# A gated DeltaNet layer on 8 cores: new order of the head's loads, and beta and decay projected from float32 h

**Trace summary.** One profiled execution on the slowest core, in us unless ns is written; L12 is line 12 of the kernel. 1 busy time (PEld: TensorE's weight loads), 2 busy tenths in 40 slices (PEclk: granted clock), 3 DMA queues, 4 the chain that ended last, 5 costly groups with the idle time before them and its releaser, 6 DMA issues. The chain is left out here.

```text
span 608.6 us, 10610 instructions; the slowest of 8 cores (599.0 to 608.6 us)
## 1 busy us (share of the span) xinstructions
PE 544.3 (89%) x4002; PEld 434.6 (71%) x4002; DVE 348.7 (57%) x689; ACT 301.5 (50%) x710; POOL 211.8 (35%) x261
## 2 busy tenths in 40 slices
PE   0369989999979899999999999997998999998892
PEld 0356768887758777888788878875886778876681
DVE  0335566746499855444434557558996644436674
ACT  4435666445645543545536354653544344548650
POOL 1233357566100440404146457630043140402550
PEclk9869999999989999999999999998999999999898
DMA  8991111324422453202022034343125313108961
GB/s 239 316 331 68 36 43 63 104 71 103 104 69 73 141 89 82 70 1 71 1 70 71 0 105 104 74 94 110 70 70 148 97 36 105 58 19 260 301 213 50
DMA packets 49075, 62.85 MB, mean 103 GB/s; under 512 B 28160, under 2 KB 36736, under 8 KB 48000
## 3 DMA queue, kind: packets, MB, share of 16 engines
q1 hardware_dynamic: 49024, 62.17, 35.1%
HBM read 55.34 MB, written 6.82 MB: 102 GB/s over the span
## 5 line engine op out<-in xcount | busy, mean ns | idle before, releaser
L1465 POOL TENSOR_TENSOR w_lo<-w_raw,w_hi 128x256 fp32r<-128x256 f32 x144 | 117.8, 850 | 245.8 <-ACT w_hi L822 243.5
L514 PE MATMUL bank<-h_hi,w_hi 128*128 128x512 f32 (+1 forms) x432 | 167.5, 393 | 7.0 <-ACT w_hi L822 7.0
L514 PE MATMUL bank<-h_lo,w_hi 128*128 128x512 f32 (+1 forms) x432 | 170.0, 399 | 0.0
L514 PE MATMUL bank<-h_hi,w_lo 128*128 128x512 f32 (+1 forms) x432 | 115.1, 388 | 0.0
L514 PEld LDWEIGHTS bank<-h_hi,w_hi 128*128 128x128 f32 x432 | 82.5, 191 | 27.2 <-issue 15.6
L514 PEld LDWEIGHTS bank<-h_lo,w_hi 128*128 128x128 f32 x432 | 82.6, 191 | 14.6 <-issue 3.4
L1095 DVE SCALAR_TENSOR_TENSOR cvv<-pre,cw,cvv 128x512 f32<-128x512 f32 x96 | 77.2, 804 | 24.9 <-ACT cvv L843 23.7
L514 PEld LDWEIGHTS bank<-h_hi,w_lo 128*128 128x128 f32 x432 | 74.6, 189 | 14.4 <-issue 1.0
L822 ACT ACTIVATE w_hi<-w_raw 128x1024 fp32r<-128x1024 f32 x48 | 50.7, 1056 | 51.1 <-PE bank L514 32.3
L1095 DVE SCALAR_TENSOR_TENSOR kc<-pre,cw,kc 128x512 f32<-128x512 f32 x48 | 43.8, 912 | 25.7 <-ACT kc L843 24.8
L835 ACT ACTIVATE pre<-bank 128x512 f32<-128x512 f32 x48 | 28.2, 588 | 21.7 <-PE bank L514 20.7
(11 more groups left out here) (224 smaller groups left out, 944.8 us busy)
## 6 DMA issues: line engine op xcount, KB each, us to landing
w_raw<-in_w_all SPq DMA_DIRECT2D x56, 512.0 KB, 4.2
v<-in_ada_mod SPq DMA_DIRECT2D x4, 1024.0 KB, 19.4
n_dram<-nv SPq DMA_DIRECT2D x8, 512.0 KB, 5.0
blk<-in_w_all SPq DMA_DIRECT2D x8, 512.0 KB, 7.4
nv<-in_x SPq DMA_DIRECT2D x4, 512.0 KB, 7.8
tx<-in_x SPq DMA_DIRECT2D x4, 512.0 KB, 17.3
kc<-in_ada_mod SPq DMA_DIRECT2D x2, 1024.0 KB, 19.7
t_dram<-blk SPq DMA_DIRECT2D x4, 512.0 KB, 3.2
```

What stands on the lines that cost most here:

```text
L514: i = mm(bank[n % 2][:, 0:QCOLS] if kind == "q" else bank[n % 2][:, :], w[:, t % 2, k * P:(k + 1) * P], src[:, k, cols], start=(r == 0), s ...
L1465: i = tt(w_lo[:, n % 2, j:j + 256], w_raw[:, n % 2, j:j + 256], w_hi[:, n % 2, j:j + 256].bitcast(F32), ALU.subtract)
```

**Starting point.**

- time, median of 3: 607.33 us (607.19 to 665.62)
- profiled execution, its own time: 610.46 us
- its span on the slowest core: 608.6 us (cores 599.0 to 608.6)
- busy TensorE / VectorE / ScalarE / GpSimd: 89% / 57% / 50% / 35%

**Reference program.**

```python
mod = silu(c) @ ada_w + ada_b
shift, scale, gate = split(mod, 3)
h = x * rsqrt(mean(x * x) + eps) * norm_w * (1 + scale) + shift
p = h @ w_in                      # q, k, v, z and 8 + 8 columns b, a
beta = sigmoid(b)
g = -exp(a_log) * softplus(a + dt_bias)
...                               # conv, silu, delta rule, gate, w_out
```

**Change tried.** The loads come in another order: x and the first weight tile, the beta and decay weights (twice, into the two halves of a 32-column tile), the rest of x, and only then the ada tiles. The head goes k tile by k tile, where before the first two k tiles were done for the first half of the tokens alone. Two of the x tiles are scaled on ScalarE. Beta and decay are projected from the masked float32 h by float32 products of 128 columns in four column groups, no longer from its two parts; the rows so gathered are turned by two products in place of sixteen. Of the low parts, all of the second half now go to VectorE, all of the first to GpSimd.

```diff
-LOW_DVE = range(5, 16, 2)
-        wba = sb("wba", [P, KT, 32], F32R)
+        wba = sb("wba", [P, KT, 32])
-        ba_rows = ada_buf[0][0:32, 0:SEQ]
+        ba_rows = ada_buf[0][:, 0:2 * P]
...
-        H_ORDER = [(i, half) for half in range(2) for i in range(2)]
-        H_ORDER += [(k, half) for k in range(2, KT) for half in range(2)]
+        H_ORDER = [(k, half) for k in range(KT) for half in range(2)]
 # sync engine
             for t in range(4):
                 sp.dma_start(x_t[t], x[t * P:(t + 1) * P, :]).then_inc(x_in[t], 16)
-            load_ada(0)
-            load_ada(1)
-            sp.dma_start(mod_b[:, :, :], mod_rows).then_inc(S["mod_in"], 16)
             load_tile(0)
-            sp.dma_start(wba_raw, w_ba).then_inc(S["wba_in"], 16)
+            for i in range(2):
+                sp.dma_start(wba[:, :, 16 * i:16 * i + 16], w_ba).then_inc(S["wba_in"], 16)
             for t in range(4, NCH):
                 sp.dma_start(x_t[t], x[t * P:(t + 1) * P, :]).then_inc(x_in[t], 16)
+            sp.dma_start(mod_b[:, :, :], mod_rows).then_inc(S["mod_in"], 16)
+            load_ada(0)
             sp.dma_start(valid_ch[:, :], valid.partition_broadcast(P)).then_inc(S["valid_in"], 16)
-            for d in range(2, KT):
+            for d in range(1, KT):
                 load_ada(d)
 # tensor engine: first_projection loses its beta and decay products
-                for part, src in enumerate((h_hi, h_lo)):
-                    i = mm(bank[BA_BANK[s]][0:32, :], wba[:, k, :], src[:, k, cols],
-                           start=(k == 0 and part == 0), stop=(k == KT - 1 and part == 1))
...
+            def first_ba(n):
+                k, half = H_ORDER[n]
+                pe.wait_ge(S["h_masked"], n + 1)
...
+                for q in range(NBLK):
+                    i = mm(bank[BA_BANK[half]][quads[q], 0:P], wba[:, k, :], hf[n % 4][:, q * P:(q + 1) * P],
+                           start=(k == 0), stop=(k == KT - 1))
+                i.then_inc(S["h_in_ba"], 1)
...
+            for n in range(3):
+                turn_x(n)
             sum_mod(0)
...
             turn_x(3)
+            for k in range(KT):
+                first_ba(2 * k)
+                first_ba(2 * k + 1)
+                if k + 1 < KT:
+                    sum_mod(k + 1)
+                for n in (2 * k, 2 * k + 1):
+                    if n + 4 < 2 * KT:
+                        turn_x(n + 4)
+                    first_projection(k, n % 2)
...
-                for t in range(NCH):
-                    p = mm(bank[CHAIN_A][:, t * 16:(t + 1) * 16], ba_rows[:, t * P:(t + 1) * P], ba_sum[:, :],
-                           start=True, stop=True)
+                for half in range(2):
+                    p = mm(bank[CHAIN_A][:, half * 64:(half + 1) * 64], ba_rows[:, half * P:(half + 1) * P],
+                           ident[:, :].rearrange("p (q n) -> p q n", q=NBLK)[:, :, 0:16], start=True, stop=True)
 # scalar engine
+            act.wait_ge(S["x_pow"], 2)
+            for t in (5, 7):
+                go(x_t[t], x_t[t], ACT.Copy, scale=xrs[:, t:t + 1]).then_inc(S["x_scaled_act"], 1)
+            for k in range(KT):
+                scale_h(2 * k)
+                scale_h(2 * k + 1)
+                high_h(2 * k)
+                high_h(2 * k + 1)
 # vector engine
             scale_x(0)
-            make_mod(0)
-            make_mod(1)
...
-            mask_h(0)
-            mask_h(1)
             scale_x(1)
-            mask_h(2)
-            mask_h(3)
-            for k in range(2, KT):
+            for k in range(KT):
                 make_mod(k)
                 mask_h(2 * k)
                 mask_h(2 * k + 1)
                 low_h(2 * k + 1)
```

More of the change, by code:

```diff
@@ L213, in build @@
         mod_b = sb("mod_b", [P, 3, KT])
-        ba_sum = sb("ba_sum", [32, 16])
         y_ss = sb("y_ss", [P, 2])
@@ L237, in build @@
         x_junk = th[:, :, :].rearrange("p s t -> p (s t)")
-        wba_raw = blk_tmp[:, 0:KT * 16].rearrange("p (k n) -> p k n", k=KT)
-        ba_rows = ada_buf[0][0:32, 0:SEQ]
+        ba_rows = ada_buf[0][:, 0:2 * P]
         out_raw = [w_raw[:, 0, :], w_raw[:, 1, :], blk[:, 0, :], blk[:, 1, :]]
@@ L315, in build @@
             const_step consts c_in mod_in cw_in valid_in wba_in bias_in head_w_in c_step
-            x_squared x_mean x_pow x_scaled x_turned h_scaled h_masked h_done h_lo_pool h_lo_dve
+            x_squared x_mean x_pow x_scaled x_scaled_act x_turned h_scaled h_masked h_in_ba h_done h_lo_pool h_lo_dve
             c_wide_done mod_mm mod_turned mod_done
-            wba_split ba_mm ba_out ba_turned g_step g_exp beta_step sums_mm tables_done
+            ba_out ba_turned g_step g_exp beta_step sums_mm tables_done
             w_hi_done w_lo_done wo_lo_done w_used projected evacuated conv_step tanh_done silu_done z_used z_silu z_gated
@@ L347, in tile_used @@
                 eng.wait_ge(S["projected"], max(n for n, first in enumerate(TILE) if first == t) + 1)
-        H_ORDER = [(i, half) for half in range(2) for i in range(2)]
-        H_ORDER += [(k, half) for k in range(2, KT) for half in range(2)]
-        H_PLACE = {kh: n for n, kh in enumerate(H_ORDER)}
+        H_ORDER = [(k, half) for k in range(KT) for half in range(2)]
         def h_ready(eng, n):
[L356 to L360, removed]
+            eng.wait_ge(S["h_lo_dve" if n % 2 else "h_lo_pool"], n // 2 + 1)
         blk_gap = BLK * (P + 1)
@@ L535, in first_projection @@
             def first_projection(k, s):
-                h_ready(pe, H_PLACE[k, s])
+                h_ready(pe, 2 * k + s)
                 if k == 0:
                     wait(pe, "w_lo_done", 1)
-                    wait(pe, "wba_split", 2)
                 cols = slice(s * HALF, (s + 1) * HALF)
@@ L546, in first_projection @@
                     i.then_inc(S["projected"], 1)
-                for part, src in enumerate((h_hi, h_lo)):
-                    i = mm(bank[BA_BANK[s]][0:32, :], wba[:, k, :], src[:, k, cols],
-                           start=(k == 0 and part == 0), stop=(k == KT - 1 and part == 1))
-                if k == KT - 1 and s == 1:
-                    i.then_inc(S["ba_mm"], 1)
+            def first_ba(n):
+                k, half = H_ORDER[n]
+                pe.wait_ge(S["h_masked"], n + 1)
+                if n == 0:
+                    pe.wait_ge(S["wba_in"], 32)
+                for q in range(NBLK):
+                    i = mm(bank[BA_BANK[half]][quads[q], 0:P], wba[:, k, :], hf[n % 4][:, q * P:(q + 1) * P],
+                           start=(k == 0), stop=(k == KT - 1))
+                i.then_inc(S["h_in_ba"], 1)
             def has_gates(n):
@@ L560, in turn_x @@
                 k, half = H_ORDER[n]
-                pe.wait_ge(S["x_scaled"], 4 * half + 4)
+                pe.wait_ge(S["x_scaled"], 2 * half + 4)
+                if half == 1:
+                    pe.wait_ge(S["x_scaled_act"], 2)
                 wait(pe, "h_scaled", n - 2)
@@ L579, in sum_mod @@
                 p.then_inc(S["mod_mm"], 1)
[L581 to L585, removed]
+            for n in range(3):
+                turn_x(n)
             sum_mod(0)
-            sum_mod(1)
-            turn_x(2)
             turn_x(3)
[L590 to L605, removed]
+            for k in range(KT):
[7 more added lines that the diff above has]
+                    first_projection(k, n % 2)
             def turn_rows():
                 pe.wait_ge(S["ba_out"], 1)
-                for t in range(NCH):
-                    p = mm(bank[CHAIN_A][:, t * 16:(t + 1) * 16], ba_rows[:, t * P:(t + 1) * P], ba_sum[:, :],
-                           start=True, stop=True)
+                for half in range(2):
+                    p = mm(bank[CHAIN_A][:, half * 64:(half + 1) * 64], ba_rows[:, half * P:(half + 1) * P],
+                           ident[:, :].rearrange("p (q n) -> p q n", q=NBLK)[:, :, 0:16], start=True, stop=True)
                 p.then_inc(S["ba_turned"], 1)
@@ L942, in _ @@
                     split_hi(0)
-                    act.wait_ge(S["wba_in"], 16)
-                    go(wba[:, :, 0:16], wba_raw, ACT.Copy).then_inc(S["wba_split"], 1)
                 act.wait_ge(x_in[t], 16)
@@ L954, in scale_h @@
                     h_ready(act, n - 4)
+                    act.wait_ge(S["h_in_ba"], n - 3)
                 go(hf[n % 4], bank[X_BANK[n % 3]][:, :], ACT.Identity, scale=mod[:, 1, k:k + 1],
@@ L961, in high_h @@
                 go(h_hi[:, k, half * HALF:(half + 1) * HALF], hf[n % 4], ACT.Copy).then_inc(S["h_done"], 1)
[L963 to L968, removed]
+            act.wait_ge(S["x_pow"], 2)
[6 more added lines that the diff above has]
+                high_h(2 * k + 1)
             split_hi(1)
             def copy_rows():
-                act.wait_ge(S["ba_mm"], 1)
-                go(ba_rows[:, 0:HALF], bank[BA_BANK[0]][0:32, :], ACT.Copy)
-                go(ba_rows[:, HALF:], bank[BA_BANK[1]][0:32, :], ACT.Copy).then_inc(S["ba_out"], 1)
```

(18 more changed lines are left out.)

**Forecast.** The head was taken to be bound by the modulation transpose chain, not TensorE. Savings of 1.5 + 0.5 + 0.5 + 1.4 = 3.9 us, all reaching the end, gave 603.4 us, expected between 597.5 and 608.5.

**After the run.** New time over old: 1.0087, so slower.

| | kernel before | changed kernel |
|---|---|---|
| time, median | 607.85 us (6 runs, 606.76 to 665.62) | 611.43 us (6 runs, 609.84 to 614.48) |
| ratio of the times | | 1.0087, 95% interval 1.0049 to 1.0125 |
| profiled execution, its own time | 610.46 us | 614.48 us |
| its span on the slowest core | 608.6 us | 612.8 us |

What follows compares the result with a forecast made beforehand.

Steps and rivals of the forecast that it cites:

- the period stays near 4.5 us: Head, from the third k tile on: modulation transposes on VectorE keep following each other by 4.5 us, the chain's order being kept.
- TensorE's time fills slack: Head: the 0.4 us or so of TensorE time saved per k tile by the column groups shortens nothing.
- the 0.5 us of slipped periods: Head, modulation chain: 0.5 us to be won from the periods in which the chain slipped.
- the first transpose near 32 us: Start of the head's modulation chain: first transpose near 32 us against 33.5 us to beat, 1.5 us won.
- 6.3 us won by loading x first: Loads before the head: 2 MB of ada out of the way brings the last x tile some 6.3 us earlier.
- 2 us lost to 2048 pieces of 64 bytes: Loads before the head: beta/decay weights in 2048 small pieces cost an estimated 2 us, from the page's queue totals.
- The shorter last tile: End of the head: the last k tile gets shorter, winning 0.5 us.
- Turning the beta and decay rows: Head: two products instead of 16 small ones turn the rows, winning about 1.4 of 1.95 us.
- The counter-case: Head: dearer pieces and two low-clock k tiles make the chain wait for sums; 3 us later, 610.5 us; no separate chance.

**Why the prediction was wrong.**

**The main cause.** The forecast was 603.4 us, faster by less than 1%; the change measured 611.43 us against 607.85 us, ratio 1.0087. TensorE ran out of code in the head. After fixed numbers of passes (215, 341, then every 126; a pass is one product in TensorE's record) it comes to a border, and stops there if the next 16 KB block of instructions has not yet come over the DMA engines. From 20 to 72 us of the eight kernels that were run, TensorE had 77 such stops of 0.3 us or more on their cores together, and each ended 1.0 to 1.6 us after a block had landed. In the changed kernel these stops made 4.9 us a core on average (0.2 us before). The transposes that pace the head took 38.6 us from the first to the last (31.4 to 70.0) instead of the 31.7 us of seven undisturbed periods. So the head ended some 4.5 us later: 6.9 us were lost there, 1.8 won at its start and 0.6 at its last tile. With 32 small products put in front, which make 64 passes, the stops came 62 or 63 passes earlier. With each ada load issued only when the sum three tiles back was done, and nothing else changed, the stop at pass 341 was gone and the ratio was 1.0029.

**The step that failed.** The prediction said that the chain transpose, modulation, scaling, low part, next transpose keeps its order, so that the period stays near 4.5 us, and that TensorE's time fills slack. The chain did keep its 4.5 us in the last three periods (59.04, 63.57, 68.09 us). In the four before them TensorE's sum came last: 5.1, 5.4, 8.2 and 5.2 us on the slowest core. Busy times of the kernel before could hardly show this, since there the same blocks mostly came in time. The block for pass 215 landed while TensorE waited 11.5 us for x (to 35.1 us) with its first two sums done. From there to pass 341 TensorE took 7.3 us, and on seven cores the block had landed 1.7 to 2.6 us before it was needed. In the changed kernel 12 of 94 passes per tile are new, it starts earlier, and it went from 215 to 341 in 5.2 us. The block also started later, 5.9 to 9.8 us after pass 215 instead of 3.5 to 6.2 us, so that TensorE stood still for 3.1 to 6.9 us on every core. On the one core of the kernel before where the block was late, the slowest, it stopped for 1.40 us; the 0.5 us of slipped periods that the prediction meant to win back came of this same stop, as the other seven cores show no slip.

Not all of the added time is missing code. Behind the long idle the clock fell: after the 3.4 us the granted clock was 0.50 of 2.4 GHz (1.2 GHz) for the next 2.5 us, and a 512-column product took 0.63 instead of 0.39 us. TensorE was slow at the start too, by the lengths of its products (the granted clock reads 1.00 there): on four cores the sum of the second tile took 1.5 to 1.9 us instead of 1.08, and the first period 5.1 to 5.5 us instead of the 4.6 us of the other four. Windows of the changed kernel's slowest core (busy time and count of TensorE, weight loads, VectorE, ScalarE, GpSimd; granted clock; DMA share; GB/s):

```profile
44.50:48.70 4.20, 0.93 (x61) 0.82 (x54) 1.18 (x1) 0.00 (x0) 0.63 (x1) 0.99 0.84 263
48.80:51.30 2.50, 2.50 (x14) 1.99 (x14) 0.74 (x4) 1.28 (x2) 0.00 (x0) 0.50 0.68 262
```

The Trainium skill (Advanced Engine Details and Errata, ISA Cache) has cache lines of 16 KB that hold 256 instructions. The trace agrees: 126 passes and their 126 weight loads are 252 recorded instructions, which leaves four for what the record leaves out, such as waits.

**The start.** The prediction put the first transpose near 32 us, after 6.3 us won by loading x first and 2 us lost to 2048 pieces of 64 bytes. It came at 31.4 us on average, so the mechanism held. The 2 us came near with some luck, as the queue totals that it was taken from don't give it: their mean of 70 ns per packet would make 8.9 us, their bytes 0.45 us. With the weights loaded in 512-byte rows instead, the first transpose came at 29.3 us, the head ended 2.5 us earlier and the ratio was 1.0041, in an interval that overlaps that of 1.0087. With the beta and decay part put alone on the old kernel, the second half of x came 2.3 us later and the ratio was 1.0061. So the pieces are the second cause of the loss, about 2 to 3 us of it by the traces, and the only one that the prediction had counted. The Trainium skill (DMA: Bandwidth & Descriptors, Why small descriptors are slow) names fixed costs per descriptor and per packet; the trace agrees in direction.

**The end of the head.** The shorter last tile was to save 0.5 us; from the last transpose to the next job's first product it took 6.5 instead of 7.2 us. Turning the beta and decay rows was to save 1.4 us of 1.95. The prediction counts passes as products there: it was eight products, recorded as 16 passes, and is now two, recorded as four. They took 0.60 us, which is 1.35 saved, but the stretch in which they stand, from the first 132-column product to the first 512-column one, got shorter by only 0.8 us (6.8 to 6.0 in the mean of the cores). What of this reached the end is not shown.

**The counter-case.** It named 610.5 us, through pieces dearer than estimated and two tiles at a low clock, so that the chain waits for its sums. The time was near, the reason mostly not: the pieces cost about what was estimated, and slow products at the start lengthened one period on four cores. The chain did wait for its sums, but for the code in them.

**What the change is worth without the two causes.** The new order with the old beta and decay projection, which has neither the small pieces nor as many passes, ran at ratio 0.9964 (605.04 us), with the head ending 3.7 us earlier. So the order of the loads and of the tiles was right, and the float32 projection with its small pieces, saving TensorE time that was not short, undid it.

**Open.** Why a block comes late is only partly shown. Between pass 215 and the start of the next block the 16 DMA engines were busy 0.98 or more of the time on seven cores of the changed kernel, but 0.98 on most cores of the kernel before too, where the block started sooner. On the core with the longest stop, 6.9 us, their share was 0.17 from 48 to 49 us, and the block started at 51.3 us. With half of the ada loads left out the idle at pass 341 shrank to 0.9 us or less, but that at pass 215 grew to as much as 3.4 us. The parts don't add up to the last microsecond either. The 32 products put in front took 0.8% off the changed kernel's time, more than its head shows, and the second weight tile was rounded 5.1 us later than before (mean of the cores), the 12th 4.9 us, but the 15th only 2.4 us and the 48th 2.9 us.

**What to carry to other kernels.**

An idle in the middle of a run of products of one accumulation, put down to nothing, is a sign of missing code: count the products up to it in two kernels, and if the number is the same, it is a border; look also for a packet of code that lands just before the engine goes on. Where many small products meet a stream of loads, their number is a cost of its own, even on an engine with slack; save instructions there, let the engine cross the border while it waits anyway, or keep the queue of loads short. And a saving on an engine that another chain paces is worth only what it takes from that chain.

**What the runs showed of the hardware.**

- TensorE stopped after 215, 341, 467, 593 and 719 passes, in seven kernels with different orders (on two cores after 340), and 62 or 63 passes earlier in the one with 64 passes put in front. There was none where the block landed 1.7 us or more before TensorE reached the place; the longest was 6.9 us.
- Each of the 77 stops of 0.3 us or more ended 1.0 to 1.6 us after a packet of 16 KB of code had landed. On the slowest core of the changed kernel the packet landed at 47.34 us and TensorE went on at 48.80 us.
- 2048 pieces of 64 bytes (128 KB) held up the loads behind them by 2.1 to 2.3 us, where one load of 64 KB in rows of 512 bytes did not.
